# Local attention with V stationary: two heads on column halves, output transposed by construction

**Profiler page.** The page is one execution under the profiler, slowest core; times in us unless marked ns, Lnnn a source line. Parts: engine busy times, 40 slices in busy tenths (PEclk is TensorE's granted clock), DMA queues, the critical chain, the costliest instruction groups (busy, mean ns, idle before and its releaser), DMA issues.

```text
span 2306.7 us, 35706 instructions
## 1 busy us (share of the span) xinstructions
PE 1949.1 (84%) x13741; PEld 1070.6 (46%) x13741; DVE 661.3 (29%) x1659; ACT 473.4 (21%) x1187; POOL 304.1 (13%) x445
## 2 busy tenths in 40 slices
PE   4799999979759989999955999999947999999990
PEld 3466666754433333333323777677533333333330
DVE  2244457746650000000026122112472000000005
ACT  2122226530001111111115233223101111111111
POOL 0000002100011212222112001000002222222111
PEclk8999999999869999999986999999968999999995
DMA  9466620061239999999962121131344999999983
GB/s 279 133 210 217 233 92 19 2 205 81 93 112 401 422 419 420 418 417 416 415 234 70 35 57 36 32 107 64 141 164 169 407 418 421 416 415 414 411 348 112
DMA packets 155763, 546.31 MB, mean 237 GB/s; under 512 B 26289, under 2 KB 65129, under 8 KB 137889
## 3 DMA queue, kind: packets, MB, share of 16 engines
q1 hardware_dynamic: 135456, 494.29, 55.0%
q0 software_dynamic: 14352, 26.89, 3.5%
q10 hardware_dynamic: 5872, 24.00, 3.0%
HBM read 537.93 MB, written 32.49 MB: 247 GB/s over the span
## 4 chain that ended last, share of the span: by engine, by line
PE 56%; DMA 31%; DVE 7%; issue 3%; ACT 2%; SPq 1%; POOL 1%; POOLq 0%; ACTq 0%; DVEq 0%
DMA BIG<-in_w 24%; PE PB L824 13%; PE PB L762 6%; PE PB L537 5%; DMA ROWS<-in_w_mod 4%; PE PB L722 4%; PE PB L847 3%; PE PB L683 3%; PE PB L711 3%; PE PB L714 2%; PE PB L490 2%; PE PB L832 2%; PE PB L581 2%; PE PB L563 2%; DMA BIG<-in_w_mod 2%
## 5 line engine op out<-in xcount | busy, mean ns | idle before, releaser
L824 PE MATMUL PB<-BIG,HT 128*64 128x512 f32 x2048 | 455.1, 597 | 45.7 <-DMA BIG<-in_w 45.7
L824 PEld LDWEIGHTS PB<-BIG,HT 128*64 128x64 f32 x2048 | 142.5, 137 | 317.5 <-issue 262.7
L847 PE MATMUL PB<-BIG,HT 128*64 128x512 f32 x1024 | 233.8, 598 | 27.3 <-DVE HT L1864 26.0
L537 PE MATMUL PB<-BIG,HT 128*128 128x384 f32 (+1 forms) x768 | 195.4, 408 | 5.6 <-ACT BIG L1066 3.9
L1858 DVE TENSOR_TENSOR HT<-HT,PB 128x256 f32<-128x256 f32 x64 | 27.0, 421 | 522.2 <-ACT HT L1192 522.2
L537 PEld LDWEIGHTS PB<-BIG,HT 128*128 128x128 f32 x768 | 122.5, 191 | 63.2 <-ACT BIG L1066 4.0
L847 PEld LDWEIGHTS PB<-BIG,HT 128*64 128x64 f32 x1024 | 73.9, 136 | 151.7 <-issue 147.7
L832 PE MATMUL PB<-BIG,HT 128*32 128x256 f32 x2176 | 124.5, 381 | 0.0
L1192 ACT ACTIVATE HT<-PB 128x256 f32<-128x256 f32 x64 | 24.6, 384 | 459.3 <-PE PB L824 459.3
L1641 DVE CUSTOM_DVE_ANT_0 BIG<-PB,BIG 128x512 f32<-128x512 f32 x64 | 44.3, 692 | 248.7 <-PE PB L661 246.8
L1352 POOL DMA_INDIRECT HT<-h_rows,IX x98 | 102.0, 1041 | 66.7 <-POOL IX L1349 52.1
(11 more groups left out here) (240 smaller groups left out, 2397.3 us busy)
## 6 DMA issues: line engine op xcount, KB each, us to landing
BIG<-in_w SPq DMA_DIRECT2D x192, 2048.0 KB, 19.4
ROWS<-in_w_mod SPq DMA_DIRECT2D x20, 2048.0 KB, 8.4
BIG<-in_w_in_odd SPq DMA_DIRECT2D x24, 512.0 KB, 5.8
OO<-expert_rows ACTq DMA_DIRECT2D x10, 1024.0 KB, 5.3
BIG<-in_w_mod SPq DMA_DIRECT2D x4, 2048.0 KB, 18.1
BIG<-in_w_in_even SPq DMA_DIRECT2D x12, 512.0 KB, 8.3
ROWS<-mod_rows SPq DMA_DIRECT2D x12, 512.0 KB, 7.5
h_rows<-OO ACTq DMA_DIRECT2D x10, 512.0 KB, 2.6
```

The source lines that it names most:

```text
L537: last = mm(PB[:, 6 + g % 2, 0:width], HT[:, k, P * t:P * (t + 1)], w[:, k, 0:width], start=k == 0, stop=k == KT - 1)
L824: last = mm(PB[CA * h:CA * (h + 1), 2 * u, :], XTA[u][:, at:at + CA], W13[u][:, :, k, 256 * h:256 * (h + 1)], start=k == 0, stop=k == KT - 1)
L847: last = mm(PB[CA * h:CA * (h + 1), 6, :], HTA[u][:, at:at + CA], W2[u][:, f, 512 * h:512 * (h + 1)], start=f == 0, stop=f == 3)
```

**Timings so far.**

| what | value |
|---|---|
| median of 3 | 2312.22 us (2311.88 to 2314.72) |
| profiled execution, its own time | 2308.62 us |
| its span | 2306.7 us |
| PE busy | 1949.1 us (84%) |
| DVE busy | 661.3 us (29%) |
| ACT busy | 473.4 us (21%) |
| mean HBM rate over the span | 247 GB/s |
| chain that ended last | PE 56%, DMA 31%, DVE 7% |
| attention part of one iteration (first scores 1371.27, next projection 1388.94) | 17.67 us |
| iteration, from projection at 1295.67 to projection at 1342.54 | 46.87 us |
| seven iterations, 1301 to 1621: PE, DVE, ACT busy | 302.6, 67.4, 99.6 us of 320 |

**Task.**

```python
def odd_mixer(h_lat, h_ctx, w_in, w_out, rpb, nbr_idx, bias_idx, with_ctx):
    ...
    def block(args):
        q_b, idx_b, bidx_b = args
        k_nb = k_l[:, idx_b]
        v_nb = v_l[:, idx_b]
        s_nb = jnp.einsum('bqhd,bqnhd->bhqn', q_b, k_nb) * scale + rpb_flat[:, bidx_b][None]
        s_cx = jnp.einsum('bqhd,bkhd->bhqk', q_b, k_c) * scale
        p = softmax_f32(jnp.concatenate([s_nb, s_cx], axis=-1)).astype(v_l.dtype)
        o = (jnp.einsum('bhqn,bqnhd->bqhd', p[..., :n_nbr], v_nb)
             + jnp.einsum('bhqk,bkhd->bqhd', p[..., n_nbr:], v_c))
        return o.reshape(b, q_b.shape[1], C_WIDTH)
    ...
    # layer 1 goes on: x = layer_norm(DN_ALPHA * x + g1 * (o @ w_out), ...), then hier_moe
```

**Change tried.** In local attention V becomes the stationary operand: each head of a pair has its own 64 columns of V on one half of the array's columns, and the transposed probabilities are moved. The output of a pair of units lies in PSUM with the two heads' dimensions on partitions and queries along the row, which is the layout that mixing wants. The row sums are per query, now along the row, so they are divided out by a factor tile: VectorE builds diagonal matrices of the reciprocals, TensorE multiplies them with a block of ones, ScalarE copies the product to SBUF, and VectorE multiplies at the read of the output. Work is ordered by pairs of units. Mixing of layer 1 reads OO directly and has no output transposes and no copies of them. The transposed probabilities get four buffers in place of two.

```diff
-                def values(u):
-                    t, s = ph.units[u]
-                    g = ph.nu * i + u
-                    ph.wait(pe, "pt_a", g + 1)
-                    if u >= 2:
-                        ph.wait(pe, "o_out", g - 1)
+                def factors(q):
+
+                    ph.wait(pe, "diag", nq * i + q + 1)
+                    if q >= 2:
+                        ph.wait(pe, "o_out", nq * i + q - 1)
+                    for m in range(2):
+                        last = mm(PB[HD * m:HD * (m + 1), 6 + q % 2, P:2 * P], ones64, DIAG[:, q % 2, m, :], start=True, stop=True)
+                    last.then_inc(ph.s("fac"), 1)
+
+                def values_T(q):
+
+                    t = ph.units[2 * q][0]
+                    ph.wait(pe, "pt_a", ph.nu * i + 2 * q + 2)
+                    ph.wait(pe, "fac_out", nq * i + q + 1)
                     for j, kt_ in enumerate(ph.jt(t)):
-
-                        last = mm(PB[:, 6 + u % 2, 0:P], PT[:, u % 2, j, :], v[:, kt_, :], start=j == 0, stop=j == 3)
+                        for m in range(2):
+                            own = slice(HD * m, HD * (m + 1))
+                            last = mm(PB[own, 6 + q % 2, 0:P], v[:, kt_, own], PT[:, 2 * (q % 2) + m, j, :], start=j == 0, stop=j == 3)
                     last.then_inc(ph.s("o"), 1)
 
+                nq = ph.nu // 2
                 scores(0)
-                for u in range(ph.nu):
-                    if u % 2 == 0 and u + 2 < ph.nu:
-                        scores(u + 2)
-
-                    trans(u)
-                    if u:
-                        values(u - 1)
-                values(ph.nu - 1)
-                ph.wait(pe, "o_out", ph.nu * (i + 1))
+                for q in range(nq):
+                    if q + 1 < nq:
+                        scores(2 * q + 2)
+                    if q:
+                        factors(q - 1)
+                    trans(2 * q)
+                    trans(2 * q + 1)
+                    if q:
+                        values_T(q - 1)
+                factors(nq - 1)
+                values_T(nq - 1)
+                ph.wait(pe, "o_out", nq * (i + 1))
...
                 def o_t(n):
-                    return bank45(OO[:, tl[n], :], (lambda: pe.wait_ge(S("o_normed"), n + 1)) if l == 0 else (lambda: None), KT if l else 4)
+                    if l:
+                        return None
+                    return bank45(OO[:, tl[n], :], lambda: pe.wait_ge(S("o_normed"), n + 1), 4)
...
-                            o = HT[:, k, P * t:P * (t + 1)] if l or k < 4 else OO[:, t, P * k:P * (k + 1)]
+                            o = HT[:, k, P * t:P * (t + 1)] if l == 0 and k < 4 else OO[:, t, P * k:P * (k + 1)]
...
                 def take(u):
-                    g = ph.nu * i + u
-                    ph.wait(act, "probs_T", g + 1)
-                    if u >= 2:
-                        ph.wait(act, "o", g - 1)
-                    fn(PT[:, u % 2, 0:4, :], PB[:, 4 + u % 2, 0:P * 4].rearrange("p (j n) -> p j n", j=4), ACT.Copy
-                       ).then_inc(ph.s("pt_a"), 1)
+                    ph.wait(act, "probs_T", ph.nu * i + u + 1)
+                    fn(PT[:, u % 4, :, :], PB[:, 4 + u % 2, :].rearrange("p (j n) -> p j n", j=4), ACT.Copy).then_inc(ph.s("pt_a"), 1)
+
+                def factors(q):
+                    ph.wait(act, "fac", nq * i + q + 1)
+                    fn(FAC[:, q % 2, :], PB[:, 6 + q % 2, P:2 * P], ACT.Copy).then_inc(ph.s("fac_out"), 1)
+
+                nq = ph.nu // 2
                 exps(0)
-                for u in range(ph.nu):
-                    if u + 1 < ph.nu:
-                        exps(u + 1)
-                    take(u)
+                exps(1)
+                for q in range(nq):
+                    if q:
+                        factors(q - 1)
+                    take(2 * q)
+                    take(2 * q + 1)
+                    if q + 1 < nq:
+                        exps(2 * q + 2)
+                        exps(2 * q + 3)
+                factors(nq - 1)
...
-                def outs(u):
-                    t, s = ph.units[u]
-                    g = ph.nu * i + u
-                    if u >= 4:
-                        ph.wait(ve, "o_out", g - 3)
-                    ph.wait(ve, "exp", g + 1)
-                    st.then(v.reciprocal(RCP[:, u % 4, 0:1], SUM[:, u % 4, 0:1]))
-                    ph.wait(ve, "o", g + 1)
-                    v.tensor_scalar(OO[:, t, ds(col(i, s), HD)], PB[:, 6 + u % 2, HD * s:HD * s + HD], RCP[:, u % 4, 0:1], None, ALU.mult
-                                    ).then_inc(ph.s("o_out"), 1)
-
+                def factors(q):
+                    a = 2 * (q % 2)
+                    ph.wait(ve, "exp", ph.nu * i + 2 * q + 2)
+                    if q >= 2:
+                        ph.wait(ve, "o_out", nq * i + q - 1)
+                    st.then(v.reciprocal(RCP[:, a:a + 2, 0:1], SUM[:, a:a + 2, 0:1]))
+                    v.tensor_tensor(DIAG[:, q % 2, :, :], ident.unsqueeze(1).to_broadcast([P, 2, P]),
+                                    RCP[:, a:a + 2, 0:1].to_broadcast([P, 2, P]), ALU.mult).then_inc(ph.s("diag"), 1)
+
+                def outs_T(q):
+                    t = ph.units[2 * q][0]
+                    ph.wait(ve, "o", nq * i + q + 1)
+                    v.tensor_tensor(OO[:, t, ds(i * P, P)], PB[:, 6 + q % 2, 0:P], FAC[:, q % 2, :], ALU.mult).then_inc(ph.s("o_out"), 1)
+
+                nq = ph.nu // 2
                 maxima(0)
                 maxima(1)
-                for u in range(ph.nu):
-                    if u + 2 < ph.nu:
-                        maxima(u + 2)
-                    if u:
-                        outs(u - 1)
-                outs(ph.nu - 1)
+                for q in range(nq):
+                    if q + 1 < nq:
+                        maxima(2 * q + 2)
+                        maxima(2 * q + 3)
+                    factors(q)
+                    if q:
+                        outs_T(q - 1)
+                outs_T(nq - 1)
```

More of the change, by code:

```diff
@@ L42 @@
 SLOT = 12288
-Q0, K0, V0, P0, PT0 = 0, 1536, 2304, 4608, 7680
+Q0, K0, V0, P0, PT0 = 0, 1536, 2304, 4608, 6656
 EQ0, EK0, EV0, EP0, EPT0, ERS0, ERT0, ERO0 = 0, 1536, 3072, 6144, 9216, 10752, 11264, 11776
@@ L167, in build @@
         KTr, V = BIG[:, K0:K0 + 768], BIG[:, V0:V0 + 768].rearrange("p (t n) -> p t n", t=NT)
-        PT = BIG[:, PT0:PT0 + 1536].rearrange("p (u j n) -> p u j n", u=2, j=6)
+        PT = BIG[:, PT0:PT0 + 2048].rearrange("p (u j n) -> p u j n", u=4, j=4)
         QE, KE = ([BIG[:, at + 768 * u:at + 768 * (u + 1)] for u in range(2)] for at in (EQ0, EK0))
@@ L309, in build @@
         PER_MAP = ("scores", "max", "exp")
-        UNIT_STEPS = PER_MAP + ("probs_T", "pt_a", "pt_d", "o", "o_out")
+        UNIT_STEPS = PER_MAP + ("probs_T", "pt_a", "pt_d", "o", "o_out", "diag", "fac", "fac_out")
         class Phase:
@@ L315, in __init__ @@
                 self.nu = len(units)
-                self.before = {w: 2 * NUNIT if w in PER_MAP else NUNIT if w in ("o", "o_out") else LAST_T for w in UNIT_STEPS}
+                self.before = {w: 2 * NUNIT if w in PER_MAP else LAST_T for w in UNIT_STEPS}
+                self.before.update(o=NUNIT, o_out=NUNIT, diag=NUNIT - NUA, fac=NUNIT - NUA, fac_out=NUNIT - NUA)
             def s(self, what):
@@ L593, in factors @@
                 def factors(n, bank):
-                    pe.wait_ge(S("diag"), n - NUA + 1)
+                    pe.wait_ge(S("att_diag"), n - NUA + 1)
                     for m in range(2):
                         last = mm(PB[HD * m:HD * (m + 1), bank, 3 * P:4 * P], ones64, DIAG[:, n % 2, m, :], start=True, stop=True)
-                    last.then_inc(S("fac"), 1)
+                    last.then_inc(S("att_fac"), 1)
                 def values_T(n, bank):
@@ L605, in values_T @@
                     pe.wait_ge(S("att_pt_d"), c + 1)
-                    pe.wait_ge(S("fac_out"), n - NUA + 1)
+                    pe.wait_ge(S("att_fac_out"), n - NUA + 1)
                     nj = n_keys(t) // P
@@ L753, in mix @@
                 def mix(n, done):
-                    wait(pe, "cTa", l, done)
-                    wait(pe, "cTd", l, done)
+                    if done is not None:
+                        wait(pe, "cTa", l, done)
+                        wait(pe, "cTd", l, done)
                     if n >= 2:
@@ L1092, in factors @@
                 def factors(n, bank):
-                    act.wait_ge(S("fac"), n - NUA + 1)
-                    fn(FAC[:, n % 2, :], PB[:, bank, 3 * P:4 * P], ACT.Copy).then_inc(S("fac_out"), 1)
+                    act.wait_ge(S("att_fac"), n - NUA + 1)
+                    fn(FAC[:, n % 2, :], PB[:, bank, 3 * P:4 * P], ACT.Copy).then_inc(S("att_fac_out"), 1)
                 def squares(t):
@@ L1127, in exps @@
                     g = ph.nu * i + u
-                    if u >= 4:
-                        ph.wait(act, "o_out", g - 3)
                     ph.wait(act, "max", g + 1)
```

(17 more changed lines are left out.)

**Predicted.** The prediction took TensorE to bound the kernel where the change acts; 5.5 us from attention plus 5.9 us from mixing made 11.4 us off 2312.2, so 2301 us, range 2292 to 2308.

**Effect.** About level: a run takes 0.45% less time than it did.

| | before | changed |
|---|---|---|
| median | 2312.22 us | 2300.34 us |
| runs | 2305.29 to 2314.72 us, 5 | 2299.57 to 2304.08 us, 5 |
| ratio | | 0.9955, 95% interval 0.9943 to 0.9966 |
| profiled execution, its span | 2306.7 us | 2297.8 us |

A forecast was written before the change was run, and what follows sets the result against it.

The forecast's parts named there:

- Mixing, forecast 5.9 us: Mixing: output transposes go, intervals of 3.07, 0.89 and 1.93 us, counted in full because TensorE leads there; 5.9 us.
- Loop, forecast 5.5 us: Attention loop: followed step by step, an iteration gains 0.4 to 1.0 us, say 0.7; 5.5 us in all.
- The saving on TensorE: Attention: values about 0.95 us a pair, factors add about 0.25; saves about 0.55 us a pair, 18 us over 8 iterations.
- ScalarE's row of exps and copies: Attention: two exps, two copies and a factor copy per pair, about 3.1 us, against some 3.2 us for TensorE.
- three points of an iteration: Attention: TensorE stands still ahead of first and last transposes; last values wait for the late factor copy; no separate sizes.
- The strongest way to the other side: Attention: pairwise order with factor round trip stalls TensorE 1.5 us an iteration more than columns give, 12 us; kernel 2318 us.
- The experts were to move forward with the rest: After mixing: the last tile's VectorE chain just moves forward, and the experts with it; no separate size.

**Why the prediction was right.**

**Main cause.** Two stretches account for the gain of 10.4 us (7.9 to 13.2). Mixing lost its output transposes and the waits for their copies: 64.31 us before, 58.66 us after. With the transposes and copies alone put back mixing took 64.32 us, and the kernel kept 4.4 us (1.2 to 7.6) of its gain. The attention loop went from 374.96 to 370.82 us, 4.14 us less, because two heads' values matmuls now run side by side on column halves of the array: a pair's take 1.02 instead of 1.78 us. The new factor matmuls, changes between shapes of matmul and new waits take most of that saving back. Routing behind them took 63.3 us in both.

**Mixing, forecast 5.9 us, measured 5.65 us.** The forecast added up three intervals of the chain that the output transposes and their waits held, 3.07, 0.89 and 1.93 us, and it held. The 0.89 us was read from a row that is the first tile's h transposes; the third tile's output transposes took 0.87 us. The rest of the difference is that the first two tiles' output matmuls, now one block, took 27.71 us where they had taken 13.74 and 13.73 us. TensorE's busy time was 62.5 of 64.3 us before and all of the 58.66 us after, so work taken out of its order came off the time.

**Loop, forecast 5.5 us, measured 4.14 us.** The forecast took 18 us of TensorE's work saved and some 12 us lost again to waits. That a large part of the saving would not arrive was right; both sizes were too large and the place of one wait was not foreseen. TensorE's busy time fell by 11.9 us and its idle time grew by 7.75 us. The two errors, about 6 and 4 us, nearly cancel, so that 5.5 us came so near is in part luck. Free of the clock at the loop's start, an iteration gained 0.50 us (six took 279.74 us before and 276.73 us after), where 0.4 to 1.0 us was forecast.

- The saving on TensorE was forecast at 0.55 us a pair, from values at 0.95 and factors at 0.25 us. Values took 1.02 us instead of 1.78, and factors 0.37 us, so a pair saves 0.39 us. For 32 pairs that is 12.5 us, near the 11.9 us by which TensorE's busy time fell, where 18 us had been reckoned. What was missing is the change between shapes of matmul (row halves for scores, full width for transposes, column halves for factors and values): with the last factor matmuls issued earlier, the values of two pairs back to back took 1.77 us, 0.885 each, half of 1.78, but a lone pair's took 1.02; the factor matmuls took 0.24 us behind values and 0.37 us between scores and transposes; in the kernel before, a unit's transposes took 0.59 us behind scores and 0.44 us behind values. A pair has four such changes where before it had two. This is read from where the blocks stand in the order; no run changed that alone. The Trainium skill, "TensorEngine Tiling (Array Packing)", Tiling Modes, says that changing the tiling mode drains TensorE, and these traces agree: entering column halves took about 0.13 us more and entering full width 0.15 us; no run shows what entering row halves takes.
- ScalarE's row of exps and copies, 3.1 us a pair, was set against 3.2 us for TensorE, so nearly level with it. It does not set the pace. With the factor copy made twice ScalarE was busy for 4.8 us more and the loop grew by 1.7 us, of which 1.4 us is at the last values of each iteration and the rest a lower clock at the loop's start; with the factor matmuls made twice TensorE was busy for 5.8 us more and the loop grew by 3.5 us. A pair takes TensorE 3.50 us (scores 1.08, factors 0.37, transposes 1.03, values 1.02), so TensorE sets the pace between the ends.
- The forecast had TensorE stand still at three points of an iteration: ahead of the first transposes whose exps are queued behind both copies, ahead of the last transposes, and ahead of the last values. The first is there but filled. With the order by pairs alone and the old values matmuls, TensorE waited 0.38 us before the second pair's transposes and the loop grew by 4.9 us, 0.6 us an iteration. In the changed kernel these transposes begin as late, but the factor matmuls of the first pair lie in that time; no wait is left, only transposes that take 1.30 us (0.65 for each unit) instead of 1.03 us. At the second point stands a wait of 0.41 us, 3.3 us in 8 iterations, for a diagonal that VectorE makes behind the last maxima, one step ahead of the last transposes. The diagonal was not foreseen, but with it made earlier the transposes waited for their exps instead and the loop took 371.2 us, no less, so the forecast's exps bind there as well. The third, 0.47 us before the last values for the copy of a factor issued late, came as forecast. Issuing that factor ahead of the third pair's values took 5.2 us off the loop, to 365.6 us, in one trace: more than the whole change had gained there.
- One iteration can be added up on the chain of waits, from the transposes of the first pair's second unit to the last values: 13.20 us before, 12.69 us after. Values, now with factors, take 5.59 us instead of 7.44 us, transposes 4.02 us instead of 3.60 us, scores 2.16 us in both, and TensorE is idle for 0.92 us more.

**The strongest way to the other side** was that the order by pairs loses more than the columns give. Its mechanism exists: the order alone, with no column halves and no factors, made the loop 0.6 us an iteration longer. But the forecast needed stalls 1.5 us an iteration above what the columns save; with the column halves and factors in the same order the loop is 9.0 us shorter, so the balance stays a gain of 0.50 us an iteration.

**What was passed on.** The experts were to move forward with the rest. They start 10.0 us earlier, but the last weight transfers only 8.9 us. In between both kernels move 394 GB/s with the DMA engines 96% busy over 500 us, so the transfers set the pace there; why the shift differs by 1.1 us in two executions stays open. It is smaller than the spread of the changed kernel's five runs, 4.5 us.

**What to carry to other kernels.**

When an operand swap halves the matmuls' columns, price the block with the matmuls in front and behind: each entry into column halves or full width cost 0.13 to 0.15 us here, a third of what a pair saved. Then walk one short loop iteration from end to end for the new helper chain (reciprocal, diagonal, matmul, copy): in the middle most of it hid, and issued last it stood in the open at the end of all 8 iterations. A layout that lets the next stage read its operand directly is worth the removed intervals in full where TensorE is busy through that stage.

**What the runs showed of the hardware.**

Float32 matmuls on two column halves ran twice as fast in a block of 16 (1.77 us for two pairs' 16 matmuls of 128 columns, against 1.79 us for 8 at full width in the run with the order by pairs alone), and 1.75 times as fast in blocks of 8 (1.02 us against 1.78 us).

In the run with the factor copy made twice, the first two tiles of mixing took 29.40 us instead of 27.71 us, TensorE busy throughout, at a mean granted clock of 0.94 of full, where the same stretch of the changed kernel had 1.00. The lower clock is all in the first 3.5 us, at a mean of 0.52, which is nearly the lower of TensorE's two levels, 1.2 GHz; from 1621.5 us on it was 1.00 again. TensorE had been busy for 342.6 of 372.5 us in the loop before it, and in the changed kernel for 342.3 of 370.8 us without such a dip at this place, so what sets it off stays open.

```profile
1617.80:1647.20 29.40, 29.40 (x66) 12.96 (x67) 10.75 (x12) 0.00 (x0) 0.56 (x1) 0.94 0.58 229
1617.80:1621.30 3.50, 3.50 (x5) 1.44 (x6) 0.00 (x0) 0.00 (x0) 0.00 (x0) 0.52 0.87 262
```

One such dip is 1.7 us, 40% of the loop's gain, and the reason to compare stretches and not one execution's total, with the granted clock of each stretch beside it.
